# A causal depthwise convolution on TensorE: 16 blocks of 4 phases against 32 blocks of 8

### Which function is being tuned?

```python
def conformer_conv(a, g, conv_w, conv_b, ln_g, ln_b):
    h = a * jax.nn.sigmoid(g)
    h = lax.conv_general_dilated(h, conv_w[:, None, :].astype(h.dtype), window_strides=(1,),
        padding=[(CONV_WIDTH - 1, 0)], dimension_numbers=('NWC', 'WIO', 'NWC'),
        feature_group_count=B_WIDTH) + conv_b
    h = layernorm(h, ln_g, ln_b)
    return jax.nn.silu(h)
```

### What does the change do?

The convolution runs on 8 phases of 16 channels: 32 blocks of 64 steps of 8 tokens, and 5 matrices instead of 9 reach the same 31 taps. Per tile that is 160 matmuls of 64 columns. What handles a block at a time follows: 32 Identity and 32 Silu of 64 columns for 16 of 128, 64 matmuls of 64 columns for the LayerNorm sums instead of 32 of 128. One `taps` now makes two blocks' first four matrices, or eight blocks' fifth: 20 of 1024 elements for 16 of 1152. hb, hsh, bs go through memory: hb is stored by 8 transfers (`store_h`) and read into hsh by 8 (`load_h`, 128 bytes a piece), bsh is stored by one and read into bs by 8 (`load_b`, 512 bytes a piece), all on SP; GpSimd no longer takes a share in tile 0. hb now shares its place with vn, with the waits that this needs. The convolution's bias and LayerNorm vectors move from gains into conv_v (48 KB); conv_w goes from 288 to 640 KB. The 128x128 matrix for the sums is loaded instead of written by VectorE. Tokens of a tile lie in another order everywhere; in the odd layer u16 and gys are therefore written in two halves per bank.

```diff
@@ -23,7 +23,10 @@
...
+PH = 8
+NB = 32
...
+        self.hb_d = dr("scr_hb", [NT, PH, 16, 8, 256], kind="Internal", dt=BF16)
+        self.bsh_d = dr("scr_bsh", [NT, 128, NB, 64], kind="Internal", dt=BF16)
@@ -148,21 +153,23 @@
...
-            self.conv = at("conv", [128, 16, 9, 4, 32], BF16, 16)
+            self.conv = at("conv", [128, NB, 4, PH, 16], BF16, 16)
+            self.convl = [at("convl%d" % k, [128, 16, PH, 16], BF16, (48, 124)[k]) for k in range(2)]
...
-            self.hb = at("hb", [128, 4, T], BF16, 124)
-            self.hsh = at("hsh", [128, 16, 40, 4], BF16, 128)
...
+            self.hb = at("hb", [128, PH, 4, 64], BF16, 120)
+            self.hsh = at("hsh", [128, NB, 20, 4], BF16, 128)
@@ -310,12 +318,25 @@
...
-    def shuffle(self, sp, dst, src, sg, key, js=LOW):
...
-        for j in js:
-            for ph in range(4):
-                sp.dma_start(out=dst[32 * ph:32 * ph + 32, j::4, :],
-                             in_=src[32 * j:32 * j + 32, :, ph * 128:ph * 128 + 128]).then_inc(sg.up(key, 16), 16)
+    def load_h(self, sp, i):
...
+        dst = self.hsh[:].rearrange("p b n t -> p b (n t)")
+        sp.wait_ge(self.hb_out.s, self.hb_out[i])
+        for h in range(PH):
+            sp.dma_start(out=dst[16 * h:16 * h + 16, :, 16:80], in_=self.hb_d[i][h].rearrange("c j (f n) -> c (j f) n", f=4)).then_inc(self.hsh_in.up(i, 16), 16)
...
+    def store_h(self, sp, i):
...
+        for j in range(8):
+            sp.dma_start(out=self.hb_d[i][:, :, j, :].rearrange("h c n -> c h n"),
+                         in_=self.hb[16 * j:16 * j + 16].rearrange("c h f n -> c h (f n)")).then_inc(self.hb_out.up(i, 16), 16)
...
+    def load_b(self, sp, i):
...
+        src = self.bsh_d[i].rearrange("(h c) (j f) n -> j c h (f n)", h=PH, j=8)
+        sp.wait_ge(self.bsh_out.s, self.bsh_out[i])
+        for j in range(8):
+            sp.dma_start(out=self.bs[16 * j:16 * j + 16].rearrange("c h f n -> c h (f n)"), in_=src[j]).then_inc(self.bs_in.up(i, 16), 16)
@@ -335,8 +356,9 @@
...
-        sp.dma_start(out=self.cw4[:], in_=d["conv_w"]).then_inc(C.up("all", 16), 16)
-        sp.dma_start(out=self.mask32[:], in_=d["c_mask32"]).then_inc(C.up("all", 16), 16)
+        sp.dma_start(out=self.cw8[:], in_=d["conv_w"]).then_inc(C.up("all", 16), 16)
+        sp.dma_start(out=self.mask16[:], in_=d["c_mask16"]).then_inc(C.up("all", 16), 16)
+        sp.dma_start(out=self.cvv[:], in_=d["conv_v"]).then_inc(C.up("all", 16), 16)
         C.at["gains"] = C.n
         self.load_x(sp, "L0", 0, None)
@@ -364,18 +386,21 @@
...
                     self.load_x(sp, "R0", 0, None)
-                sp.wait_ge(A.s, A["silu", i - 1, 15])
-                if i == 1:
-                    sp.wait_ge(self.memn_out.s, self.memn_out["all"])
-                self.unshuffle(sp, self.bs, self.bsh, self.bs_in, i - 1, (0, 1) if i == 1 else LOW)
+                sp.wait_ge(A.s, A["silu", i - 1, NB - 1])
+                sp.dma_start(out=self.bsh_d[i - 1], in_=self.bsh[:]).then_inc(self.bsh_out.up(i - 1, 16), 16)
             if i < NT:
                 sp.wait_ge(V.s, V["hg", i, 3])
+                self.store_h(sp, i)
+            if i > 0:
+                if i == 1:
+                    sp.wait_ge(P.s, P[("mrms",)])
+                    sp.wait_ge(self.memn_out.s, self.memn_out["all"])
+                self.load_b(sp, i - 1)
+            if i < NT:
                 if i > 0:
                     sp.wait_ge(P.s, P["cv", i - 1, 3])
                     sp.wait_ge(G.s, G["halo", i - 1])
-                else:
-                    sp.wait_ge(G.s, G["halo0"])
-                self.shuffle(sp, self.hsh[:].rearrange("p b n t -> p b (n t)")[:, :, 32:160], self.hb, self.hsh_in, i, (0, 1) if i == 0 else LOW)
+                self.load_h(sp, i)
                 if i == NT - 1:
                     self.store_fold(sp, last - 1)
                     self.store_fold(sp, last)
@@ -505,25 +530,20 @@
...
-        g.tensor_tensor(*self.taps(2)).then_inc(G.up(("conv", 2)))
+        for b in (2, 16):
+            g.tensor_tensor(*self.taps(b)).then_inc(G.up(("conv", b)))
         for seg in (2, 3):
             g.dma_start(out=self.l0_wi[:, seg], in_=d["l0_w_in"][:, seg - 2]).then_inc(self.wi_in[seg].up("all", 16), 16)
-        g.wait_ge(V.s, V["hg", 0, 3])
-        g.wait_ge(G.s, G["halo0"])
-        self.shuffle(g, self.hsh[:].rearrange("p b n t -> p b (n t)")[:, :, 32:160], self.hb, self.hshb_in, 0, (2, 3))
+        g.dma_start(out=self.phase_bf[:], in_=d["c_phase"]).then_inc(self.phase_in.up("all", 16), 16)
@@ -682,8 +700,17 @@
...
...
-                self.mask32[:].unsqueeze(1).to_broadcast([128, 36, 32]), ALU.mult)
+        if b < 16:
+            dst = self.conv[:, 2 * b:2 * b + 2].rearrange("p b m s c -> p (b m s) c")
+        else:
+            dst = self.convl[(b - 16) // 2][:, 8 * (b % 2):8 * (b % 2) + 8].rearrange("p b s c -> p (b s) c")
+        return (dst, self.cw8[:, 64 * b:64 * b + 64].unsqueeze(2).to_broadcast([128, 64, 16]),
+                self.mask16[:].unsqueeze(1).to_broadcast([128, 64, 16]), ALU.mult)
...
...
+        return w.rearrange("p s c -> p (s c)")
@@ -903,11 +930,10 @@
...
             pb = self.open(pe, ("cv", i, k), "a")
-            for j in range(4):
-                b = 4 * k + j
-                for m in range(9):
-                    n = pe.matmul(pb[:, j * 128:(j + 1) * 128], self.conv[:, b, m].rearrange("p s c -> p (s c)"), hs[:, b, 32 - 4 * m:160 - 4 * m],
-                                  start=m == 0, stop=m == 8)
+            for j in range(8):
+                b = 8 * k + j
+                for m in range(5):
+                    n = pe.matmul(pb[:, j * 64:(j + 1) * 64], self.tap(b, m), hs[:, b, 16 - 4 * m:80 - 4 * m], start=m == 0, stop=m == 4)
@@ -925,13 +951,15 @@
...
+                if b % 8 == 0:
...
+                n = pe.matmul(pb[:, 0:64], self.phase_bf[:], src[:, b, :], start=b == 0, stop=b == NB - 1)
             n.then_inc(P.up((nm, i)))
@@ -1150,7 +1176,7 @@
...
+                self.group(pe, (nm, i, dc), rd, lambda kc: self.l1_wo[:, kc, o + dc * 128:o + (dc + 1) * 128], lambda kc: self.gy[:, :, kc, :].rearrange("p f (z n) -> p z f n", z=2), 4,
@@ -1331,10 +1357,9 @@
...
+        for b in range(8 * k, 8 * k + 8):
+            a.activation(self.bsh[:, b, :], self.ysh[:, b, :], AF.Silu, bias=self.cvv[:, LB + b:LB + b + 1],
+                         scale=self.cvv[:, LG + b:LG + b + 1]).then_inc(A.up(("silu", i, b)))
@@ -1357,8 +1382,8 @@
...
-            a.wait_ge(V.s, V["conv", 15])
-            a.wait_ge(G.s, G["conv", 2])
+            a.wait_ge(V.s, V["gw"])
+            a.wait_ge(G.s, G["conv", 16])
@@ -1379,12 +1404,12 @@
...
-            for j in range(4):
-                b = 4 * k + j
-                a.activation(self.ysh[:, b, :], pb[:, j * 128:(j + 1) * 128], AF.Identity, bias=self.gv[:, G_CB + b:G_CB + b + 1],
+            for j in range(8):
+                b = 8 * k + j
+                a.activation(self.ysh[:, b, :], pb[:, j * 64:(j + 1) * 64], AF.Identity, bias=self.cvv[:, CB + b:CB + b + 1],
                              scale=0.5).then_inc(A.up(("ev", "cv", i, k)))
@@ -1469,8 +1494,9 @@
...
+            for z in range(2):
+                a.activation(self.u16[:, :, cc, 64 * z:64 * z + 64].rearrange("p f (a i) -> p f a i", a=4), pb[:, z], AF.Copy).then_inc(A.up(("ev", "u", i, cc)))
@@ -1481,10 +1507,12 @@
...
-                a.activation(gys[:, :, k], self.bank_of(("y", i, k)).rearrange("p (j x i) -> p j i x", j=4, x=8), AF.Gelu).then_inc(A.up(("ev", "y", i, k)))
...
+                for z in range(2):
+                    a.activation(gys[:, :, k, z], pb[:, :, z], AF.Gelu).then_inc(A.up(("ev", "y", i, k)))
@@ -1607,14 +1635,11 @@
...
         for fc in range(5):
-            for b in ((3, 4, 5), (6, 7), (8, 9), (10, 11), (12, 13, 14, 15))[fc]:
+            for b in ((3, 4, 5), (6, 7), (8, 9), (10, 11), (17, 18, 19, 12, 13, 14, 15))[fc]:
                 v.tensor_tensor(*self.taps(b)).then_inc(V.up(("conv", b)))
@@ -1833,24 +1858,25 @@
...
-            v.wait_ge(self.hsh_in.s, self.hsh_in[i - 1])
...
+            v.wait_ge(P.s, P["sg", i - 1, 3])
+        h8 = lambda ap: ap.rearrange("p (h n) -> p h n", h=PH)
+        v.scalar_tensor_tensor(self.hb[:, :, fc, :], h8(self.scr[:, fc % 2, :]), 1.0, h8(self.bank_of(("ba", i, fc))), ALU.add, ALU.mult).then_inc(V.up(("hg", i, fc)))
@@ -1889,6 +1915,7 @@
...
         v.wait_ge(A.s, A["rv", i])
+        v.wait_ge(self.hb_out.s, self.hb_out[i])
         for tb in range(4):
...
```

More of the change, by code:

```diff
@@ L927, in pe_lnsums @@
             pb = self.open(pe, (nm, i), "v")
-            for b in range(16):
-                if b % 4 == 0:
+            for b in range(NB):
+                if (nm, i, b) == ("lnm", 0, 0):
+                    pe.wait_ge(self.phase_in.s, self.phase_in["all"])
+                if b % 8 == 0:
                     if nm == "lnm":
-                        pe.wait_ge(G.s, G["y16", i, b // 4])
```

(38 more changed lines are left out.)

79 lines of the change are left out of this document (36 added, 43 removed).

### Where does the old version spend its time?

One profiled execution on the slowest core, in us unless ns is written; L12 is line 12 of the kernel. 1 busy time (PEld: TensorE's weight loads), 2 busy tenths in 40 slices (PEclk: granted clock), 3 DMA queues, 4 the chain that ended last, 5 costly groups with the idle time before them and its releaser, 6 DMA issues.

```text
span 3244.8 us, 49905 instructions; the slowest of 8 cores (3226.6 to 3244.8 us)
## 1 busy us (share of the span) xinstructions
PE 3124.5 (96%) x17404; PEld 1534.7 (47%) x17404; DVE 1387.1 (43%) x2390; ACT 1156.1 (36%) x2267; POOL 403.0 (12%) x437
## 2 busy tenths in 40 slices
PE   7899999899999999999999897999999999999998
PEld 4455565344444444444444554444444444444446
DVE  7644445687323223222324986566323223223222
ACT  4565566445223222321321334555213222222311
POOL 2111110000111111211210110000001111100100
PEclk9999999899999999999999999999999999999999
DMA  8566777634951201102133676685701101101100
GB/s 188 156 160 166 198 192 211 181 140 163 207 117 46 59 27 53 52 27 65 39 81 139 137 160 149 132 208 157 191 1 53 50 3 52 53 1 53 53 27 27
DMA packets 116802, 338.56 MB, mean 104 GB/s; under 512 B 32928, under 2 KB 47264, under 8 KB 109392
## 3 DMA queue, kind: packets, MB, share of 16 engines
q1 hardware_dynamic: 93520, 228.00, 21.7%
q0 software_dynamic: 23040, 107.36, 18.1%
HBM read 250.59 MB, written 125.63 MB: 116 GB/s over the span
## 4 chain that ended last, share of the span: by engine, by line
PE 86%; DVE 6%; ACT 2%; DMA 2%; issue 2%; SPq 2%; DVEq 0%; ACTq 0%
PE ps L757 78%; PE ps L909 2%; SPq L323 2%; PE ps L1052 1%; DMA gy<-gys 1%; ACT sq L1171 1%; PE ps L730 1%; PE ps L818 1%; PE ps L968 1%; DVE xn L1533 1%; DVE cst L1909 1%; DVE cp0a L1920 0%; PE ps L934 0%; PE ps L839 0%; DMA xA<-scr_res 0%
## 5 line engine op out<-in xcount | busy, mean ns | idle before, releaser
L757 PE MATMUL ps<-xn,wgu 128*128 128x512 bf16 x5632 | 1225.4, 379 | 3.4 <-DVE xn L1533 2.9
L757 PEld LDWEIGHTS ps<-xn,wgu 128*128 128x128 bf16 x5632 | 551.4, 98 | 671.0 <-issue 8.6
L1959 DVE TENSOR_TENSOR hid<-scr,ps 128x512 bf16<-128x512 f32 x352 | 242.1, 688 | 914.7 <-PE ps L757 559.7
L1445 ACT ACTIVATE scr<-ps 128x512 f32<-128x512 f32 x352 | 210.2, 597 | 1048.0 <-PE ps L757 1047.7
L757 PE MATMUL ps<-hid,wdn 128*128 128x512 bf16 x2640 | 572.6, 379 | 0.0
L757 PEld LDWEIGHTS ps<-hid,wdn 128*128 128x128 bf16 x2640 | 258.2, 98 | 311.0
L1542 DVE TENSOR_TENSOR xB<-xB,ps 128x512 f32<-128x512 f32 x160 | 108.0, 687 | 328.6 <-PE ps L757 326.3
L757 PE MATMUL ps<-cm,xn 128*128 128x512 bf16 x1024 | 237.5, 390 | 11.4 <-DVE xn L1533 6.8
L757 PE MATMUL ps<-cpt,cvw 128*128 128x512 bf16 x1024 | 229.3, 383 | 4.0 <-ACT cpt L1414 4.0
L757 PE MATMUL ps<-xn,l_wi 128*128 128x512 bf16 x832 | 187.3, 383 | 5.2 <-DVE xn L1533 4.1
L749 POOL TENSOR_TENSOR rstd<-rstd,sq 128x512 f32<-128x512 f32 x140 | 161.8, 1156 | 105.6 <-ACT sq L1171 97.5
(11 more groups left out here) (283 smaller groups left out, 2913.6 us busy)
## 6 DMA issues: line engine op xcount, KB each, us to landing
scr_res<-xB SPq DMA_DIRECT2D x68, 512.0 KB, 4.7
xA<-scr_res SPq DMA_DIRECT2D x52, 512.0 KB, 6.7
...
```

What stands on the lines that cost most here:

```text
L757: i = pe.matmul(pb, lhs(k), rhs(k), start=k == 0, stop=k == n - 1)
L1445: a.activation(self.scr[:, hc % 2, :], self.bank_of(("ga", li, u, hc)), AF.Silu).then_inc(A.up(("ev", "ga", li, u, hc)))
L1959: v.tensor_tensor(self.hid[:, hc, :], self.scr[:, hc % 2, :], self.bank_of(("up", li, u, hc)), ALU.mult).then_inc(V.up(("hid", li, u, hc)))
```

### How long did it take before?

| | before |
|---|---|
| median of 3 runs | 3242.52 us (3239.17 to 3787.06) |
| profiled execution | 3246.36 us, span of its slowest core 3244.8 us |
| spans of the 8 cores | 3226.6 to 3244.8 us, granted clock 0.984 to 0.989 |
| TensorE busy | 3124.5 us, 96% of the span, 17404 matmuls |
| VectorE / ScalarE / GpSimd busy | 1387.1 / 1156.1 / 403.0 us |
| the convolution's matmuls (L909) | 70.1 us, 1152 of them |

### What did the forecast say?

TensorE was taken as the bound, continuous only because ScalarE just keeps pace. Delays of 30.5, clock 9 and odd layer 1 make 40.5 us: 3287 beside the profiled 3246.4, 3283 beside the median 3242.5; range 3255 to 3308.

### Did it help?

Slower: a run takes 1.6% more time than it did.

| | before | after |
|---|---|---|
| undisturbed runs | 3239.17 to 3243.05 us | 3294.06, 3296.54 us |
| ratio, 95% interval | 1 | 1.0161 (1.0145 to 1.0178) |
| profiled execution (span) | 3246.36 (3244.8) us | 3296.54 (3295.0) us |
| TensorE / ScalarE busy | 3124.5 / 1156.1 us | 3119.1 / 1212.4 us |
| first output group eo of the even layer | 116.59 us | 125.72 us |

Of the ten executions behind the ratio four were disturbed (a die at a low clock) and are left out. The kernel became 1.6% slower, within the 2% called "no change" ahead; the forecast was 3283 in 3255 to 3308. By the profiled executions the delay is 50.2 us where the sum said 40.5. All of it lies in the even layer and just behind it: 48.5 at the last eo, 50.4 at the output matmuls of cross-attention behind it (600.72 and 651.11).

A forecast was written before the change was run, and what follows sets the result against it.

The forecast's parts named there:

- TensorE's part: Convolution, from its start S: 3.37 us a tile saved, all handed back as idle pieces within the same tile.
- ScalarE's costs: Smaller operations on ScalarE: a convolution bank every 2.37 us, 32 Silus in 10.7 us, 4.4 us more a tile.
- The stop before the third av group: Steady tiles: TensorE stops 3.3 us, waiting for VectorE's hb behind the longer Silus; a tile is 3.3 us longer.
- The start: Up to the first eo: 9.4 us later, as bsh is stored behind the reload of x 0; bounds 5 and 14.
- Tile 4: Tile 4 to 5: -1.1 us, as TensorE's 2.8 us wait goes with SP's queue 2.9 us earlier, against 3.3 longer.
- the rival of the h gather: Loads into hsh end last if an issue on SP takes 3 us, not 0.65: 3311 us; chance 7%.
- The clock term: TensorE's clock falls behind six stops of 3 us or more, 1.5 us each: 9 us, bounds 0 and 18.
- the last bs: End of the even layer: bs lands later behind longer Silus, with a shorter load, adding 1.5 us of delay.
- the 1 us put on the odd layer: Odd layer: two half gelus per bank for one, on a path TensorE waited for in 5 tiles: 1 us.
- the saving arriving: Rival: ScalarE's small operations cost in proportion to columns, so the convolution's saving arrives: 3225 us; chance 5%.
- a partly hidden middle: Rival: the stops are there but VectorE or ScalarE find slack, half the delay: 3250 us or so; chance 12%.
- clock falls more often: Rival: the clock falls after the bank waits also: 3292 to 3300 us, counted in the main case's range (76%).

The follow-up runs named there:

- b_iden2: The kernel before with each of its 16 Identities a tile made as two of 64 columns; ratio 1.0017 to the kernel before, last eo at 592.4 us.
- b_silu2: The kernel before with each of its 16 Silus a tile made as two of 64 columns; ratio 1.0125 to the kernel before, last eo at 625.5 us.
- a_sigmix: The changed kernel with the sigmoids of glu 1 to 3 put between the Silu groups from tile 2 on; ratio 1.0038 to the kernel before.
- a_start: The changed kernel with the reload of x 0 moved behind the loads of bs in tile 1; ratio 1.0125 to the kernel before.

### Why was the prediction right, and where it missed?

**TensorE's part** held: 160 matmuls of 64 columns in 4.9 us with their latency, glu 0 at S + 11.7 (11.5), so the saving was handed back as idle pieces before sg and glu 0. b_iden2 shows the mechanism from the other side. What the step left out is that glu 0 then runs at a lower clock: the Silus start at S + 25.5, not 23.5, and the av groups come later by as much, so that the stop between them kept its size.

**ScalarE's costs** held to the hundredth: bank period 2.38 (2.37), Silus 10.72 (10.7). The Trainium skill (ScalarE: Activation LUTs, What ACT_TABLE_LOAD costs) has the Silu's spacing right too; for the Identity it would give 0.240, and the rows show (1.73 - 0.33)/7 = 0.200 (one Identity of the new size takes 0.33): the measurement decides.

**The stop before the third av group** held in place and size: 3.24 in each of tiles 3 to 7 (3.3). b_silu2 makes it alone, a_sigmix takes it away.

**The start** came out right partly by luck: +9.1 for +9.4. The forecast chain is there. The store of bsh stood behind x 0 and landed at 119.1 (119), the last load at 125.5 (126), eo at 125.7:

```profile
108.53 10.56 DMA scr_bsh<-bsh
...
122.77 2.71 DMA bs<-scr_bsh
```

But the wait for bs at eo was only 1.89 us, and a_start took it away and gained 1.4. A second chain, not in the sum, is nearly as long: hb of tile 1, 8.6 us late, of which 1.7 fit GpSimd's second taps operation beside xn and 2.1 are the Silus that outlast memn. The reason given for tile 1, memn at 103.3, measured 104.8.

**Tile 4** failed: from its convolution to that of tile 5 it is 4.6 us longer (medians of the cores) where -1.1, and +0.4 with the clock, was forecast. "The 2.8 goes", because SP's queue would come 2.9 us earlier: it doesn't. The issues into hsh cost 1.2 us each, not 0.65. SP, tile 5:

```profile
406.24 3.64 SPq L331 DMA_DIRECT2D scr_hb<-hb  x8
409.98 5.15 SPq L339 DMA_DIRECT2D bs<-scr_bsh  x8
415.34 9.60 SPq L326 DMA_DIRECT2D hsh<-scr_hb  x8
```

Over at 424.94, 21.5 us after the last Silu (21.9 in the kernel before, 19.0 forecast). SP then waited for s5c's landing, and TensorE waited 3.06 for rstd instead of 2.83. GpSimd's copy came 10 us ahead of the convolution, so the rival of the h gather had its lever half right (1.2 us an issue; it needed 2.5) and no effect in the steady tiles.

**The clock term** was mis-sized, by more than the 9.7 us that the sum is short. Nine us for six stops, 18 as a bound; the windows show some 20 more than before. The working gave a clock price to the av stops only, six times 1.5, and that price was about right: the groups behind the six stops take 7.3 us more a core than 3.62 each. But the clock also fell behind the waits of 0.5 to 1.8 us at the banks (glu 0 in 5.30), which the working had called handed back at no cost. A tile from convolution to convolution is 5.5 us longer (tile 5 to 6) where 3.3 + 1.5 was forecast.

**The idle time**, from first to last eo, was forecast at 21.1 + 23.6 = 44.7 and is 43, but partly by luck. Between the convolutions of tiles 4 and 5 it grew by 5.5 us where 2.3 was forecast. Smaller misses the other way made up for it: 6.7 for 7.7 from tile 1 to 2, and 2.8 for 4.9 behind the last convolution. There the last bs, put at 1.5, made TensorE wait 0.8 us in two cores of eight and not at all in the others. Of the 1 us put on the odd layer nothing shows: the delay is 50.4 us ahead of it and 50.2 at the end.

The rivals: the saving arriving (3225) and a partly hidden middle fell, as did the h gather; "clock falls more often", 3292 to 3300, is what happened.
